# Moving the modulation sums of the third block into the feed-forward parts in front of it

### What is the reference?

```python
def second_block(x, c, ctx, c_ctx, w_mod, ...):
    sc = jax.nn.silu(c)
    scc = jax.nn.silu(c_ctx)
    c_mod = sc @ w_mod + b_mod                        # 1024 -> 6144
    cc_mod = scc @ w_mod[:, :2048] + b_mod[:2048]
    shift1, scale1, gate1, shift2, scale2, gate2 = jnp.split(c_mod, 6)
    h  = rms_norm(x, norm1) * (1 + scale1) + shift1
    hc = rms_norm(ctx, norm1) * (1 + cc_mod[1024:2048]) + cc_mod[:1024]
    # queries, keys, values, gates and the scan's inputs from h @ w_in;
    # keys, values and the scan's inputs of the context from hc @ w_in
    x = x + gate1 * merge(window_attention, scan, grid_attention)
    h2 = rms_norm(x, norm2) * (1 + scale2) + shift2
    x = x + gate2 * conv_ffn(h2)
    return rms_norm(x, final_norm)
```

### What does the change do?

The 24 units of `w_mod` leave the ring. They have an input of their own, and ScalarE's queue loads them in halves of 512 KB into three small buffers (`mod_w`). VectorE multiplies and adds four slices of a half behind each of the first 16 steps of the four feed-forward parts (`mod_part`); the running sums lie in `hT`. Behind each of those parts TensorE adds up the partitions with 16 products of two columns (`s.mod`), and VectorE reads them out with `take_mod`. The load of the context, its squares, its norm sum and its norm go into the fourth feed-forward part, and the products of the context's keys and values stand in front of the norm of `x` in `last`. The diff, cut to its core:

```diff
@@ -356,6 +358,7 @@
     r.put("sq9", [P, KT, T])
     r.put("fpad", [P, 2, T + 2])
     r.put("fsum", [P, 2, T])
+    r.put("mod_w", [P, 3, KT // 2, T])
     ends = [r.at]
     out.update(r.made)
 
@@ -401,6 +404,8 @@
         out.update(r.made)
 
     row = T * 4
+    assert keep.at - keep.begin["cr"] >= KT * row
+    over(keep.begin["cr"], ("ctxT", [P, KT, T]))
     over(area + KT * row + row, ("bd", [P, JT, T]), ("kd", [P, JT, T]))
     over(area + KT * row + row, ("states", [P, 3, JT, P]))
     over(r.begin["prn"], ("otok", [P, 2, NH * HD]))
...
@@ -550,6 +550,16 @@
     if kind == 2:
         return u, three(raw[:, :], 2)[:, c % 2, :], b.dh[:, c % 4, :], b.dl[:, c % 4, :]
     return u, three(raw[:, :], KT)[:, :, (c % 2) * P:(c % 2 + 1) * P], b.wh[:, c % 2, kind, :, :], b.wl[:, c % 2, kind, :, :]
+
+
+MOD_HALVES = [0, 8, 16, 32, 48]
+
+
+def mod_half_of(f, c):
+
+    q, row = divmod(c, 2) if f < 2 else (c, 0)
+    n = q // 2 * 2 + row if f < 2 else q // 2
+    return MOD_HALVES[f] + q, q % 2, row, n
 
 
 def lanes(h):
@@ -613,6 +623,16 @@
             if c + 1 < FT:
                 gate_up(c + 1)
             down(c)
+            if f == 2 * DEPTH - 1 and c == 15:
+                norm_sum(6, b.sq9)
+        if f < 2 * DEPTH:
+            te.wait_ge(s.mod_half, MOD_HALVES[f + 1])
+            if f:
+                te.wait_ge(s.mods, f)
+            for n in range(KT):
+                for j in range(2):
+                    m = mm(ps[6][:, 4 * n + 2 * j:4 * n + 2 * j + 2], b.hT[:, n, j * P:(j + 1) * P], ones[:, 0:2])
+            m.then_inc(s.mod, 1)
 
     def mixer(l):
         lora = b.pw[:, 0:NH * HD]
@@ -622,6 +642,8 @@
             g = SIDE_AT[step, k]
             if g >= 2:
                 te.wait_ge(*side_taken(s, l, g - 2))
+            else:
+                te.wait_ge(s.mods, 2 * l + 1)
             return ps[6 + g % 2]
 
         def turning(*use):
@@ -918,36 +940,6 @@
                 steps[name](*args)
 
     def last():
-        te.wait_ge(s.sc_silu, 1)
-
-        def flip_rows(u):
-            te.wait_ge(s.mod_row, u + 1)
-            for j in range(2):
-                o = 2 * (2 * u + j)
-                m = te.transpose(ps[0][:, o:o + 2], b.mrows[:, u % 2, j * P:(j + 1) * P], ident[0:2, 0:2])
-            m.then_inc(s.mod_flip, 1)
-
-        for u in range(24):
-            unit = unit_of("mod", DEPTH, u)
-            landed(te, s, unit)
-            w = three(b.ring[unit % SLOTS][:, :], KT)
-            bank = ps[1 + u % 4]
-            if u >= 4:
-                te.wait_ge(s.mod_row, u - 3)
-            if u >= 8 and u % 2:
-                i = (u - 9) // 2
-                te.wait_ge(s.mod_sum, i + 1)
-                m = mm(bank[0:2, 0:T], ones[:, 0:2], b.summed[:, i % 2, :])
-            else:
-                for k in range(KT):
-                    m = mm(bank[0:2, 0:T], b.sc[:, 2 * k:2 * k + 2], w[:, k, :], start=k == 0, stop=k == KT - 1)
-            m.then_inc(s.mod, 1)
-            if u:
-                flip_rows(u - 1)
-        flip_rows(23)
-        norm_sum(6, b.sq8)
-        norm_sum(7, b.sq8)
-
         def half(u, j):
             return three(b.ring[u % SLOTS][:, :], KT)[:, :, j * P:(j + 1) * P]
 
@@ -956,18 +948,29 @@
                 m = mm(out, w[:, k, :], b.hT[:, k, 0:width], start=k == 0, stop=k == KT - 1)
             return m
 
-        te.wait_ge(s.h, 64)
+        te.wait_ge(s.h, 56)
         u = unit_of("kv", DEPTH, 0)
         landed(te, s, u)
         for j in range(2):
-            project(ps[j][:, :], half(u, j), 2 * T).then_inc(s.lp, 1)
-        u = unit_of("kv", DEPTH, 1)
-        landed(te, s, u)
-        w = three(b.ring[u % SLOTS][:, :], KT)
-        for ti in range(4):
+            for k in range(KT):
+                mm(ps[j][:, T:2 * T], half(u, j)[:, k, :], b.hT[:, k, T:2 * T], start=k == 0, stop=k == KT - 1)
+        norm_sum(7, b.sq8)
+        landed(te, s, u + 1)
+        w = three(b.ring[(u + 1) % SLOTS][:, :], KT)
+
+        def values(ti):
             for k in range(KT):
                 m = mm(ps[2 + ti][:, 0:2 * P], b.hT[:, k, ti * P:(ti + 1) * P], w[:, k, :], start=k == 0, stop=k == KT - 1)
-            m.then_inc(s.lp, 1)
+            return m
+
+        te.wait_ge(s.x, 8 * DEPTH)
+        values(2)
+        values(3)
+        te.wait_ge(s.h, 64)
+        for j in range(2):
+            project(ps[j][:, 0:T], half(u, j), T).then_inc(s.lp, 1)
+        values(0).then_inc(s.lp, 1)
+        values(1).then_inc(s.lp, 3)
         for j in range(8):
             u = unit_of("q", DEPTH, j // 2)
             if j % 2 == 0:
...
@@ -1251,12 +1255,21 @@
     def settle():
         sc.wait_ge(s.own_a, own.n)
 
+    def squares_part(n, src, square, i):
+        sc.wait_ge(*x_ready(s, n, i))
+        act(square[:, 2 * i:2 * i + 2, :], src[:, 2 * i:2 * i + 2, :], ACT.Square).then_inc(s.square, 1)
+
     def squares(n, src, square):
-        if n in (7, 9):
+        if n == 9:
             sc.wait_ge(s.norm_sum, n)
         for i in range(4):
-            sc.wait_ge(*x_ready(s, n, i))
-            act(square[:, 2 * i:2 * i + 2, :], src[:, 2 * i:2 * i + 2, :], ACT.Square).then_inc(s.square, 1)
+            squares_part(n, src, square, i)
+
+    def load_mod(n):
+        if n >= 3:
+            sc.wait_ge(s.mod_half, n - 2)
+        src = w_mod[n // 2, :, n % 2 * (UNIT // 2):(n % 2 + 1) * (UNIT // 2)]
+        sc.dma_start(b.mod_w[:, n % 3, :, :].rearrange("p a b -> p (a b)"), src).then_inc(s.mod_slot[n % 3], 16)
 
     def root(n):
         sc.wait_ge(s.norm_sum, n + 1)
@@ -1278,6 +1291,12 @@
             sc.wait_ge(s.csum, c + 1)
             act(b.sg[:, c % 2, :], b.fsum[:, c % 2, :], ACT.Silu).then_inc(s.sg, 1)
 
+        if f < 2 * DEPTH:
+            load_mod(MOD_HALVES[f])
+            load_mod(MOD_HALVES[f] + 1)
+        if f == 2 * DEPTH - 1:
+            sc.dma_start(b.cs[:, :], cs_in).then_inc(s.loaded_last, 16)
+            sc.dma_start(b.ctxT[:, :, :], ctxT_in).then_inc(s.loaded_last, 16)
         split(0, 0)
         split(1, 0)
         root(n)
@@ -1286,11 +1305,22 @@
             act(b.hh[:, k, :], b.hT[:, k, 0:T], ACT.Copy).then_inc(s.hh, 1)
         for kind, c in ((0, 1), (1, 1), (2, 0)):
             split(kind, c)
+        if f == 0:
+            sc.wait_ge(s.loaded_mix, 64)
+            act(b.sc[:, :], column(b.pp, SP2, "c"), ACT.Silu).then_inc(s.sc_silu, 1)
         for c in range(FT):
             silu_tile(c)
             for kind, ahead in ((0, 2), (1, 2), (2, 1)):
                 if c + ahead < FT:
                     split(kind, c + ahead)
+            if f < 2 * DEPTH and c < 2 * KT:
+                n, _, row, _ = mod_half_of(f, c)
+                if row == 0 and n + 2 < MOD_HALVES[f + 1]:
+                    load_mod(n + 2)
+            if f == 2 * DEPTH - 1 and 8 <= c < 12:
+                squares_part(6, b.ctxT, b.sq9, c - 8)
+            if f == 2 * DEPTH - 1 and c == 17:
+                root(6)
 
     def mixer(l):
         def col(name):
@@ -1473,15 +1503,7 @@
                 steps[name](*args)
 
     def last():
-        act(b.sc[:, :], column(b.pp, SP2, "c"), ACT.Silu).then_inc(s.sc_silu, 1)
-        for u in range(24):
-            sc.wait_ge(s.mod, u + 1)
-            if u >= 2:
-                sc.wait_ge(s.mod_flip, u - 1)
-            act(b.mrows[:, u % 2, :], ps[1 + u % 4][0:2, 0:T], ACT.Copy).then_inc(s.mod_row, 1)
-        squares(6, b.xT, b.sq8)
-        root(6)
-        squares(7, b.ctxT, b.sq8)
+        squares(7, b.xT, b.sq8)
         sc.wait_ge(s.h, 56)
         root(7)
 
@@ -1643,10 +1665,6 @@
             sc.dma_start(b.pw[:, :], p_wide[l + 1, :, :]).then_inc(s.loaded_wide, 16)
         squares(3 * l + 2, b.xT, b.hT[:, :, T:2 * T])
         ffn(2 * l + 1, 3 * l + 2)
-    sc.wait_ge(s.x, 8 * DEPTH)
-    sc.dma_start(b.cs[:, :], cs_in).then_inc(s.loaded_last, 16)
-    sc.dma_start(b.ctxT[:, :, :], ctxT_in).then_inc(s.loaded_last, 16)
-    sc.wait_ge(s.loaded_last, 32)
     last()
     squares(8, b.xT, b.sq9)
     ffn(2 * DEPTH, 8)
...
+
+    mod_reads = {1: 1, 3: 2, 4: 3, 7: 4}
+
     def norm(n, dst, src, g, shift=None, each=None):
         ve.wait_ge(s.norm_root, n + 1)
         ve.reciprocal(b.rstd[:, :], b.rstd[:, :]).then_inc(s.own_v, own.one())
+        if n in mod_reads:
+            ve.wait_ge(s.mod, mod_reads[n])
         settle()
         for k in range(KT):
             if shift is None:
@@ -1681,6 +1706,55 @@
         if each is not None:
             each(KT - 1)
 
+    def mod_part(f, c):
+        n, part, row, at = mod_half_of(f, c)
+        total = b.hT[:, at, 0:T]
+        w = b.mod_w[:, n % 3, :, :]
+        ve.wait_ge(s.mod_slot[n % 3], 16 * (n // 3 + 1))
+        ve.wait_ge(s.sc_silu, 1)
+        for i in range(KT // 2):
+            k = KT // 2 * part + i
+            weight = b.sc[:, 2 * k + row:2 * k + row + 1]
+            if k == 0:
+                e = ts(total, w[:, i, :], weight, None, ALU.mult)
+            else:
+                settle()
```

(150 more changed lines are left out.)

### Where does the old version spend its time?

How to read it: one execution, slowest core, us unless ns; L and a number is a source line. 1 busy time by engine, 2 the same in 40 slices (tenths; PEclk the granted TensorE clock), 3 DMA queues, 4 the chain that set the end, 5 groups by cost and what they waited for, 6 DMA issues and landing times.

```text
span 2343.5 us, 31616 instructions
## 1 busy us (share of the span) xinstructions
PE 2142.4 (91%) x13686; PEld 1852.2 (79%) x13686; DVE 1030.5 (44%) x1796; ACT 731.7 (31%) x1191; POOL 0.2 (0%) x4
## 2 busy tenths in 40 slices
PE   6999897989998999897989998899899899788997
PEld 6998676879998998676879995366456678678997
DVE  4554233336555554142336552603344444317665
ACT  4332303334334332303334330203323222204442
POOL 0000000000000000000000000000000000000000
PEclk9999998999999999998999999997899999798999
DMA  7543221125443453221114545820111222044550
GB/s 282 188 174 124 92 103 40 55 79 197 173 183 142 182 186 126 90 90 54 55 73 175 185 180 199 323 87 21 36 36 55 72 90 90 24 174 149 192 180 19
DMA packets 41498, 291.61 MB, mean 124 GB/s; under 512 B 4752, under 2 KB 5904, under 8 KB 6416
## 3 DMA queue, kind: packets, MB, share of 16 engines
q1 hardware_dynamic: 38736, 282.08, 33.1%
q10 hardware_dynamic: 2624, 7.50, 0.8%
HBM read 288.52 MB, written 1.05 MB: 124 GB/s over the span
## 4 chain that ended last, share of the span: by engine, by line
PE 87%; DVE 6%; ACT 4%; DMA 2%; issue 1%; ACTq 0%; DVEq 0%; SPq 0%
PE ps L573 85%; DVE rstd L1670 1%; DMA ring<-in_w_last 1%; PE ps L1018 1%; DMA pl<-in_p_layers 1%; DVE hT L1676 0%; DVE hT L1678 0%; ACT wh L1270 0%; DVE hT L1839 0%; DMA ctxT<-in_ctxT 0%; PE ps L731 0%; DVE hT L1674 0%; ACT hT L1259 0%; ACT L1263 0%; ACT L1398 0%
## 5 line engine op out<-in xcount | busy, mean ns | idle before, releaser
L573 PE MATMUL ps<-hh,wh 128*128 128x256 f32 x1760 | 506.9, 288 | 25.0 <-DVE hl L1692 24.3
L573 PE MATMUL ps<-hl,wh 128*128 128x256 f32 x1760 | 503.0, 286 | 0.0
L573 PE MATMUL ps<-hh,wl 128*128 128x256 f32 x1760 | 502.9, 286 | 0.0
L573 PE MATMUL ps<-hT,ring 128*128 128x256 f32 (+1 forms) x1376 | 392.3, 438 | 22.1 <-DVE hT L1678 12.7
L573 PEld LDWEIGHTS ps<-hh,wh 128*128 128x128 f32 x1760 | 341.9, 194 | 29.8 <-issue 26.2
L573 PEld LDWEIGHTS ps<-hT,ring 128*128 128x128 f32 x1376 | 267.2, 200 | 122.5 <-issue 72.8
L573 PEld LDWEIGHTS ps<-hl,wh 128*128 128x128 f32 x1760 | 343.1, 195 | 0.0
L573 PEld LDWEIGHTS ps<-hh,wl 128*128 128x128 f32 x1760 | 343.1, 195 | 0.0
L1688 DVE TENSOR_TENSOR wl<-ring,wh 128x1024 fp32r<-128x1024 f32 x220 | 258.9, 1218 | 28.2 <-ACT wh L1270 28.2
L573 PE MATMUL ps<-xh,dh 128*128 128x256 f32 x880 | 249.1, 283 | 0.9 <-DVE xl L1712 0.9
L573 PE MATMUL ps<-xl,dh 128*128 128x256 f32 x880 | 249.0, 283 | 0.0
(11 more groups left out here) (371 smaller groups left out, 2441.8 us busy)
## 6 DMA issues: line engine op xcount, KB each, us to landing
ring<-in_w_layers SPq DMA_DIRECT2D x172, 1024.0 KB, 4.9
ring<-in_w_last SPq DMA_DIRECT2D x97, 1024.0 KB, 5.0
bias<-in_cl ACTq DMA_DIRECT2D x1, 1152.0 KB, 21.0
cs<-in_cs ACTq DMA_DIRECT2D x1, 1088.0 KB, 4.9
xT<-in_xT ACTq DMA_DIRECT2D x1, 1024.0 KB, 10.5
ctxT<-in_ctxT ACTq DMA_DIRECT2D x1, 1024.0 KB, 7.1
out_x<-hT ACTq DMA_DIRECT2D x1, 1024.0 KB, 5.1
pw<-in_p_wide ACTq DMA_DIRECT2D x2, 384.0 KB, 13.1
```

The source lines that it names most:

```text
L573: return te.matmul(out, lhsT, rhs, start=start, stop=stop, skip_group_check=group)
```

### How long did it take before?

| | |
|---|---|
| time, median of 3 | 2338.5 us (2335.5 to 2344.9) |
| the profiled execution: time, span | 2345.3 us, 2343.5 us |
| TensorE busy | 2142.4 us (91%) |
| VectorE busy | 1030.5 us (44%) |
| ScalarE busy | 731.7 us (31%) |
| granted TensorE clock, mean | 0.947 |
| weights through the ring | 172 + 97 transfers of 1 MB, 4.9 to 5.0 us each to landing |
| the chain that ended last, by engine | PE 87%, DVE 6%, ACT 4%, DMA 2%, issue 1% |

### What did the forecast say?

TensorE was taken to set the pace in the feed-forward parts and stand almost idle in the modulation gap. Savings of 77 and 16 us, together 93, less 14 added, gave net 79: 2260 us, range 2246 to 2281.

### What happened to the run time?

New time over old: 0.9656, so faster.

The kernel with the change takes 2260.42 us (median of 4 runs, 2256.95 to 2263.94); the kernel before took 2341.59 us over the 4 runs taken by then. The ratio is 0.9656, with a 95% interval of 0.9628 to 0.9684: 81 us, or 3.4%, faster. The profiled executions differ by 84.7 us (spans 2343.5 and 2258.8 us).

What follows compares the result with a forecast made beforehand.

Steps and rivals of the forecast that it cites:

- The old stage: Between the fourth feed-forward part and the first projection: some 77 us of the 100.8 us gap would be gone.
- rest of the gap: Residual, closing products, context's key products, norm sum, root, reciprocal and norm pieces before the first projection: about 24 us stay.
- The sums are free: In the feed-forward parts: VectorE's sums, about 2 us per part in an 8.7 us period, 4.7 busy, should cost nothing.
- the strongest way to a slower kernel: Dependent steps or a late half unit delay the splits: 1.6 us for each of 64 pieces, 102 added, 2361 us; slower 0.03.
- The context's products leave the projections: Third block's projections: about 14 us of context key and value products leave, 16 with the slow first products.
- What is added: Added time at boundaries, in the fourth feed-forward part, for reading sums and for transfers at the start: 14 us in all.
- The closing products that TensorE makes behind the first three parts: At three feed-forward boundaries: waiting for these products would add 2.4 us each, 7 in all.
- the context's norm sum in it: Inside the fourth feed-forward part: this norm sum, moved there, would add 3.7 us.
- Reading the sums: Reading out the modulation sums would add 1.5 us.
- The weights' transfers at the start: At the start of the kernel: transfers of weights would add 2 us.

### Why was the prediction right?

The prediction was 2260 us and the time is 2260.42 us. The main cause of the gain is that the third block's modulation, which kept everything else waiting for most of 101 us behind the fourth feed-forward part, is now summed by VectorE in time in which it stood idle beside a busy TensorE: from that part to the first projection 24.1 us pass in place of 100.8, and the sums add nothing to the parts. The agreement to 0.4 us is luck in its last digits: several terms were off and cancel, and the time of one kernel moves by some us from run to run.

- **The old stage was serial and its removal is a gain in full.** Predicted 77 us less, measured 76.7. About 8 of them are not the modulation's own: ScalarE waited for the context's load before it released the first product, 7.8 us from the issue of the loads (1429.12 us) to that product (1436.94). The prediction had counted them in the 101 us without naming them; that an earlier load alone would have saved them was not run. Predicted rest of the gap 24 us, measured 24.1. The agreement is a little flattering: a table load of ScalarE, 1.3 us, is on the path and was not in the sum, while the closing products took 3.6 in place of 4 us.
- **The sums are free.** Predicted from a step of the feed-forward parts of 8.7 us, 4.7 of which VectorE was busy, and 2 us of sums per step. With one closing product in place of 16 behind each part and all sums and transfers kept, the first three parts took 201.76, 203.27 and 201.81 us, against 201.72, 202.92 and 202.39 before the change. With three quarters of the sums left out the parts kept their length to 0.01 us in two of the three; with the sums done twice the kernel took 2259.93 us; with them done three times 2367.86 us. The fear that dependent steps or late weights would hold TensorE was named as the strongest way to a slower kernel, with 1.6 us for each of 64 pieces; the runs show that this way exists and begins only behind the 2.07 us that the trace shows as idle: one more piece of 2.04 us per step fits, two more cost 1.6 to 2.0 us a step.
- **It is the engine that pays, not the place.** With three quarters of VectorE's sums left out and the two-row products that all of `w_mod` needs added on TensorE, in the same place inside the feed-forward parts, the kernel took 2365.34 us, more than before the change. The Trainium skill ("Perfetto Trace Analysis", Optimization Strategy) says that where the most-contended engine changes over time, performance may be improved by interleaving those stretches. This case agrees with one condition that the runs add: 2260 us with the work on the engine that was idle there, 2365 us with it on the one that was full.
- **The context's products leave the projections.** Predicted 16 us, measured 15.9. With only the context's norm and products put back the kernel took 2277.72 us, so the share of the context's norm and products is 13 us by stages (16 less in the projections, 3 more in front of them) and 17 by the medians, and the rest, the modulation with that wait for the load, is the larger by far.
- **What is added.** Predicted 14 us in all, measured 12.4 at the end of the fourth part. Its pieces are off and cancel. The closing products that TensorE makes behind the first three parts were put at 2.4 us each, 7 in all, and came to 8.9: behind the second part it is 0.7, since ScalarE's copies and its table load end 1.2 us behind the norm sum there in the kernel before and hide as much; behind the first and the third it is 3.6 and 4.6, since the norm sum behind the closing products ran partly at the lower clock (5.3 and 6.6 in place of 3.7 us). With one closing product in place of 16 those parts were 3.5, 0.3 and 5.2 us shorter, 9.0 us in all. The fourth part grew by 3.5 us; the context's norm sum in it had been put at 3.7. Reading the sums was put at 1.5 us and has no stretch of its own in which it shows. The weights' transfers at the start were put at 2 us, and the start is 0.2 us longer. The lower clock was not in the prediction at all.
- **Behind it** the rest is 4.5 us shorter, which was not forecast. No instruction there was changed, and it is no smooth scatter either. From the mark behind the third block's first scores (1630.90 us before, 1550.70 after) to the end, the eight traces took three lengths: 702.0 us (with one closing product, with doubled sums), 708.1 to 708.3 (the changed kernel, one slice of four, products on TensorE, tripled sums), 712.3 and 712.6 (with the context put back, before the change). Where the time was shorter the granted clock was higher by 0.01 to 0.04. What picks the length is open, so about 4 of the 84.7 us between the two traces are luck as far as these runs can tell.

### What carries over to other kernels?

Work that depends on nothing in front of it can be hidden, but only on an engine with idle time per step of the loop that hides it: read the step's length and the wait that ends last on that engine (here 4.02 us before the change, 2.07 us with pieces of 2.04 us in it), compare it with the piece, and expect next to no cost up to that number and nearly full cost beyond it. The same amount of work on the engine that limits the loop loses what the move has gained. Look also at the small closing step: 16 products, 3.6 us together, behind each of four parts took back 12 us, since they stand on the path there and the granted clock fell behind two of the four.

### What did the runs show of the hardware?

The clock of TensorE fell while it was working without a pause. Behind each of the first four feed-forward parts (part 1 to part 4) of the changed kernel come 16 closing products of two columns, 32 records, and behind part 3 they took 3.9 us with a norm sum of 16 records after them. The granted clock there (windows of TensorE):

```profile
core 0: us, PE busy (x), PEclk, DMA share, GB/s
...
925.40:929.30 3.90, 3.90 (x35) 0.88 0.00 0
929.30:935.90 6.60, 6.60 (x17) 0.55 0.00 0
```

TensorE's two levels are 1.2 and 2.4 GHz, the lower one being 0.5 of the higher; a window of 2.0 us inside this norm sum (931 to 933 us) shows 0.50. Behind part 1 the products had 0.97 and the norm sum 0.69. Behind parts 2 and 4 the same products and what followed them had 1.00.

The other runs show that this does not hang on the place alone. In the six traces that keep the 16 closing products, the norm sum behind parts 1 and 3 took 5.2 to 6.8 us all twelve times. Behind part 2 it took 3.7 us in three and 5.4 to 6.7 us in the other three, those with products on TensorE, with doubled and with tripled sums. In the kernel before, which has no closing products, and with one product of 32 columns in their place the norm sum took 3.72 us behind each of the three parts; TensorE stood idle for 1.3 to 1.5 us in front of it there. So the fall goes with the 16 closing products and the missing pause together; no run tells these two apart, and why some boundaries are spared is open. The Trainium skill ("TensorE: Matmul & The Clock Gate", What's actually happening) describes a gate that follows how busy TensorE has been. These runs agree that there are two levels, and show the lower one behind a stretch (925.40 to 929.30 us) in which TensorE's records followed one another without a gap.
